# Dependency names per xT tile, and the final LayerNorm staged in scratch with stores on ScalarE's queue

### Which function is being tuned?

```python
proj = x @ w_in
q, k, v, g, cb, cc, cx, gr, gc = jnp.split(proj, SPLIT_IDX, axis=-1)
...
m = jax.nn.sigmoid(gr) * r + jax.nn.sigmoid(gc) * c
h = layer_norm(DEEPNORM_ALPHA * x + m @ w_o, ln1_g, ln1_b)
a, b = jnp.split(h @ w_up, 2, axis=-1)
y = layer_norm(DEEPNORM_ALPHA * h + (jax.nn.silu(a) * b) @ w_down, ln2_g, ln2_b)
```

### What does the change do?

The name "xT" becomes one name per tile, and each projection names the tiles that it reads. The four scratch tensors become slices of one. In F2c the normalised rows go to a half of that scratch (tile t to half t mod 2) in place of xs0 or xs1, and the store of y is issued from ScalarE's queue, with semaphores of its own. The arithmetic is the same.

```diff
-        scr = [sb(f"scr{i}", (128, 512), F32) for i in range(4)]
+        scrT = sb("scr", (128, 2048), F32)
+        scr = [scrT[:, i * 512:(i + 1) * 512] for i in range(4)]
...
+            def xTn(tok0, ntok):
+                return [f"xT{t_}" for t_ in range(tok0 // 128, (tok0 + ntok) // 128)]
...
-                                 reads=[f"P{bk}"], writes=["xT"])
+                                 reads=[f"P{bk}"], writes=[f"xT{t}"])
...
-                                S.op("pe", f, reads=["W", "xT"], writes=[f"P{bk}"])
+                                S.op("pe", f, reads=["W"] + xTn(tok0, ntok), writes=[f"P{bk}"])
...
-                        S.op("pe", f, reads=["W", "xT"], writes=[f"P{bk}"])
+                        S.op("pe", f, reads=["W", f"xT{t}"], writes=[f"P{bk}"])
...
+                def stg(t):
+                    p_ = t % 2
+                    return scrT[:, p_ * 1024:(p_ + 1) * 1024], [f"scr{2 * p_}", f"scr{2 * p_ + 1}"]
+
                 def fin(t):
-                    sl = t % 2
-                    ln_b(f"xs{sl}", xsb[sl][:])
-                    S.dma("sp", f"xs{sl}", [(tiles[t]["y"], xsb[sl][:])], reads=[f"xs{sl}"])
+                    dst, names = stg(t)
+                    S.op("dve", lambda: nc.vector.tensor_tensor(out=dst, in0=dst, in1=lnp[0][:], op=ALU.mult),
+                         reads=names + ["lnp"], writes=names)
+                    S.op("dve", lambda: nc.vector.tensor_tensor(out=dst, in0=dst, in1=lnp[1][:], op=ALU.add),
+                         reads=names + ["lnp"], writes=names)
+                    S.dma("act", f"yo{t % 2}", [(tiles[t]["y"], dst)], reads=names)
...
-                    ln_a2(f"hh{t}", hh[:, t, :], f"xs{sl}", xsb[sl][:], t)
+                    dst, names = stg(t)
+                    c0 = 12 + 4 * (t % 8)
+                    S.op("dve", lambda: nc.vector.scalar_tensor_tensor(out=stat[:, c0 + 3:c0 + 4], in0=stat[:, c0:c0 + 1], scalar=-1.0,
+                                                                        in1=stat[:, c0 + 2:c0 + 3], op0=ALU.mult, op1=ALU.mult),
+                         reads=[f"mv{c0}", f"rstd{c0}"], writes=[f"nmr{c0}"])
+                    S.op("act", lambda: nc.scalar.activation(out=dst, in_=hh[:, t, :], func=AF.Identity,
+                                                             scale=stat[:, c0 + 2:c0 + 3], bias=stat[:, c0 + 3:c0 + 4]),
+                         reads=[f"hh{t}", f"rstd{c0}", f"nmr{c0}"], writes=names)
```

More of the change, by code:

```diff
@@ L590, in f @@
                                     return ins
-                                S.op("pe", f, reads=["W", "xT"], writes=[f"P{b0 + j}"])
+                                S.op("pe", f, reads=["W"] + xTn(tok0, ntok), writes=[f"P{b0 + j}"])
                             cxs = scr[0][:, 0:ntok]
@@ L661, in ph_B2 @@
                             S.op("pe", f_r, reads=["W", "goT"], writes=[f"P{b0}"])
-                            for j, src, rname in ((0, cvT, "cvT"), (1, xT, "xT"), (2, xT, "xT")):
+                            for j, src, rname in ((0, cvT, ["cvT"]), (1, xT, xTn(tok0, ntok)), (2, xT, xTn(tok0, ntok))):
                                 def f(j=j, src=src, tk=tk, b0=b0, ci=ci, ntok=ntok):
@@ L667, in f @@
                                     return ins
-                                S.op("pe", f, reads=["W", rname], writes=[f"P{b0 + 1 + j}"])
+                                S.op("pe", f, reads=["W"] + rname, writes=[f"P{b0 + 1 + j}"])
                             sa_, sb_ = (0, 1) if b0 == 0 else (2, 3)
```

### Where does the old version spend its time?

One profiled execution on the slowest core, in us unless ns is written; L12 is line 12 of the kernel. 1 busy time (PEld: TensorE's weight loads), 2 busy tenths in 40 slices (PEclk: granted clock), 3 DMA queues, 4 the chain that ended last, 5 costly groups with the idle time before them and its releaser, 6 DMA issues.

```text
span 2066.6 us, 29390 instructions; the slowest of 8 cores (2057.2 to 2066.6 us)
## 1 busy us (share of the span) xinstructions
PE 1717.1 (83%) x10186; PEld 1013.6 (49%) x10264; DVE 875.5 (42%) x1761; ACT 517.8 (25%) x1013; POOL 283.6 (14%) x402
## 2 busy tenths in 40 slices
PE   3888867897799758878999779976788898987997
PEld 2344434554466633433556446764334355644676
DVE  1544555224224734444632422473544363242247
ACT  0434341112211114444111221111444411122111
POOL 1011210111111101112111111110111211111111
PEclk9999999999799969999999989986999999998998
DMA  9366866795588763445688547964434767754793
GB/s 215 83 113 122 142 101 74 120 102 96 62 103 108 133 167 49 61 62 69 75 102 105 99 62 102 117 133 123 72 53 71 99 80 120 108 95 62 102 117 99
DMA packets 279587, 205.51 MB, mean 99 GB/s; under 512 B 5634, under 2 KB 260738, under 8 KB 279444
## 3 DMA queue, kind: packets, MB, share of 16 engines
q0 software_dynamic: 258576, 146.32, 55.5%
q1 hardware_dynamic: 20868, 57.32, 8.1%
HBM read 329.97 MB, written 19.96 MB: 169 GB/s over the span
## 4 chain that ended last, share of the span: by engine, by line
PE 65%; DVE 14%; issue 8%; ACT 6%; DMA 5%; POOL 1%; DVEq 0%; SPq 0%; ACTq 0%; POOLq 0%
PE P L785 17%; PE P L665 9%; PE P L588 7%; PE P L659 6%; PE P L423 6%; PE P L408 5%; PE P L803 5%; PE P L360 4%; DMA sb_xs<-xp 3%; PE P L525 2%; DVE sb_stat L689 2%; ACT sb_R L737 1%; DVE sb_og L447 1%; DVE sb_scr L616 1%; ACT sb_junk L548 1%
## 5 line engine op out<-in xcount | busy, mean ns | idle before, releaser
L785 PE MATMUL P<-sb_R,sb_W 128*128 128x384 bf16 (+2 forms) x2101 | 349.3, 329 | 13.1 <-DVE sb_R L742 12.3
L785 PEld LDWEIGHTS P<-sb_R,sb_W 128*128 128x128 bf16 x2112 | 208.7, 99 | 153.7 <-issue 18.8
L588 PE MATMUL P<-sb_R,sb_W 128*128 128x384 bf16 (+2 forms) x1145 | 197.1, 332 | 19.5 <-DVE sb_ub L577 16.3
L665 PE MATMUL P<-sb_R,sb_W 128*128 128x384 bf16 (+2 forms) x1152 | 195.2, 326 | 1.7 <-DVE sb_R L619 1.7
L793 DVE TENSOR_TENSOR sb_R<-P,sb_scr 128x384 bf16<-128x384 f32 (+2 forms) x132 | 73.6, 558 | 279.3 <-PE P L785 270.5
L803 PE MATMUL P<-sb_W,sb_R 128*128 128x256 bf16 x1584 | 173.6, 273 | 3.2 <-DVE sb_R L793 2.0
L803 PEld LDWEIGHTS P<-sb_W,sb_R 128*128 128x128 bf16 x1584 | 154.7, 98 | 22.5 <-issue 4.6
L588 PEld LDWEIGHTS P<-sb_R,sb_W 128*128 128x128 bf16 x1152 | 112.7, 100 | 102.8 <-issue 32.3
L89 POOL DMA_DIRECT2D sb_W<-w_in x108 | 95.8, 896 | 474.5 <-PE P L360 214.3
L360 PE MATMUL P<-sb_R,sb_W 128*128 128x384 bf16 (+2 forms) x764 | 148.2, 362 | 3.2 <-DVE sb_R L336 3.0
L665 PEld LDWEIGHTS P<-sb_R,sb_W 128*128 128x128 bf16 x1152 | 112.8, 98 | 76.7 <-issue 2.1
(11 more groups left out here) (97 smaller groups left out, 1933.6 us busy)
## 6 DMA issues: line engine op xcount, KB each, us to landing
sb_W<-w_in POOLq DMA_DIRECT2D x84, 512.0 KB, 11.6
sb_W<-w_up POOLq DMA_DIRECT2D x66, 512.0 KB, 8.1
sb_W<-w_in POOLq DMA_DIRECT2D x24, 1024.0 KB, 9.6
sb_W<-w_dn POOLq DMA_DIRECT2D x12, 1408.0 KB, 12.9
sb_xs<-xp SPq DMA_DIRECT2D x32, 512.0 KB, 6.5
sb_W<-w_ro POOLq DMA_DIRECT2D x12, 1024.0 KB, 11.8
sb_Ss<-sret SPq DMA_DIRECT2D x16, 512.0 KB, 7.7
ss_o<-sb_Ss SPq DMA_DIRECT2D x16, 512.0 KB, 3.5
```

The source lines that it names most:

```text
L588: ins = nc.tensor.matmul(P[bk][:, 0:ntok], wblk(wb, j)[:, kc, ci * 128: ci * 128 + 128], xT[:, kc, tk], start=(kc == 0), stop=(kc == 7))
L665: ins = nc.tensor.matmul(P[b0 + 1 + j][:, 0:ntok], wblk(wb, j)[:, kc, ci * 128: ci * 128 + 128], src[:, kc, tk], start=(kc == 0), stop=(kc ...
L785: ins = nc.tensor.matmul(P[b0 + ab][:, 0:ntok], wblk(wb, ab)[:, kc, ji * 128: ji * 128 + 128], hT[:, kc, tk], start=(kc == 0), stop=(kc == 7))
```

### How long did it take before?

| | |
|---|---|
| time, median of 2 runs | 2078.46 us (2070.99 to 2085.92) |
| time of the profiled execution | 2067.99 us |
| its span on the slowest core | 2066.6 us (all cores 2057.2 to 2066.6) |
| TensorE (PE) busy | 1717.1 us, 83% |
| VectorE (DVE) busy | 875.5 us, 42% |
| ScalarE (ACT) busy | 517.8 us, 25% |
| chain that ended last, by engine | PE 65%, DVE 14%, issue 8%, ACT 6%, DMA 5% |
| transposes of A0 (L326) | 83.3 us of TensorE idle time ahead of them, 76.2 of it ended by the load of x |

### What did the forecast say?

The borders between supertiles were taken as bound by a chain of stores and loads, not TensorE; 20 us saved at each, 40 in all, from 2071 to 2078 us gave 2035 us, range 2019 to 2053.

### Did it help?

The kernel now needs 2.1% less time.

| | before | after |
|---|---|---|
| time, median | 2071.57 us | 2030.03 us |
| ratio after to before | | 0.9788 (95% interval 0.9764 to 0.9811) |
| span of the profiled execution, slowest core | 2066.6 us | 2032.8 us |
| granted TensorE clock, mean, by core | 0.934 to 0.936 | 0.944 to 0.947 |
| TensorE (PE) busy | 1717.1 us | 1721.9 us |

The kernel is 2.1% faster, 41.5 us by the medians, and the interval lies on both sides of 2%. TensorE's work and the bytes are the same, so the time came out of waiting. A profile is of the run's slowest core: core 2 before, core 5 after, others in the experiments.

The account below looks back on a forecast made before the run.

Parts of the forecast that it names:

- the mechanism that the prediction named: At both supertile borders, x of tiles 0 and 1 and the cos/sin table land during the last down projection.
- The sum: At each border the projections start earlier, at about 735 in place of 755.16 us: 20 us each, 40 in all.
- the upper bound: Loads of x at the borders, sharing DMA engines with a weight load: at most 7.5 us each, from 4.6.
- the finer names: Per-tile names of xT ahead of the projections: only the wait for the last copy is saved, under 1 us.
- A row that was misread: At the first border, the 7.84 us store from 719.69 us was taken as storing the last normalised rows.
- The strongest doubt: ScalarE waiting at stores delays normalisations and copies about 1 us in 18 tiles: some 2095 us; over 2% slower, 0.03.

### Why was the prediction right, and where its terms were off?

**The main cause.** The change moves the first loads of the next supertile's x from behind the stores of y to underneath the last down projection. This is the mechanism that the prediction named. The proof is one wait: the whole change, with only the first load of x made to wait for the last stores again, took 2062 to 2064 us, against 2030.03 us without that wait and 2071.17 us for the kernel before. In the trace the time without a projection at the two borders between supertiles fell from 43.5 and 41.6 us to 23.7 and 23.8 us, means of eight cores: 37.6 us together, of 41.5 us measured.

**Two holds, neither of use to lift alone.** Before the change x was held twice: its buffers were still to be stored from, and its loads stood behind those stores in SyncE's queue (with the scratch they needed no store any more, and were still issued only at 722.90 us, right behind the last one). With the scratch but the stores on SyncE's queue the kernel took 2065.88 us; with ScalarE's queue but y in the x buffers, 2059.80 us; with the names alone, which both of these hold too, 2063.66 us. So beyond the names the scratch alone gave nothing that can be measured, the queue alone about 4 us (2.2 and 1.6 us at the two borders in the means of the cores, though the interval of its time overlaps that of the names), and both together 34 us. The Trainium skill ("DMA: Bandwidth & Descriptors", "Issuing engines are not separate DMA queues") says that DMAs issued from several engines run on the same 16 DMA engines, and that this saves only the time of issuing, usually small. The trace agrees on the engines: ScalarE's stores appear as a queue of their own, with 9.44 MB that SyncE's queue no longer carries (57.32 to 47.88 MB), both counted on the same 16 engines, and the bytes in all are the same (205.51 and 205.52 MB). On the saving the measurement decides: with y in scratch, moving the stores to the other queue was worth 36 us (2065.88 to 2030.03), because loads that were ready no longer stood behind stores that were not.

**The sum.** The prediction put the first projection of the second supertile at about 735 us in place of 755.16, and 20 us a border, 40 in all, for 2035 us; 2030.03 us were measured. It came at 733.59 us on the profiled core, and the borders gave 19.8 and 17.8 us in the mean of the cores. The transposes started at 709.62 and 714.92 us (predicted 710 and 715), and the last x landed at 731.61 us (predicted 731 to 734). The loads, taken as 4.6 to 7.5 us each, took 4.21 and 9.40 us where they were on the chain, so the upper bound was short by 2 us: that load ran beside the weight load issued at 718.79 us, which the prediction had counted, and beside the last store of y (724.49) and the LayerNorm parameters (from 724.44), which it had not. That the last x still landed in time is in part luck, since the short load made up for the long one.

**A term that was too small.** The prediction gave the finer names "next to nothing", under 1 us for the last copy. With the names alone the kernel gained 7.5 us by the medians, 0.41% by the ratio (interval 0.25 to 0.57%). At each of the three starts of a supertile the projections came 1.2 us sooner after the last transpose, because they no longer wait for the copy of the last tile; the first supertile was left out of the sum. Another 2.3 us are in the projections behind the two borders, which ran at the lower clock for a shorter time (2.0 and 1.3 us in place of 3.6 and 4.4); some 2 us stay open. In the whole change the borders gave 37.6 us in place of 40, the 1.2 us of the names at each among them. Beyond them the traces show 1.2 us at the first start and 1.3 us in shorter projections, neither of them in the sum: that the total fits better than the borders do is luck.

**A row that was misread.** The store of 7.84 us at 719.69 us was taken for that of the last rows. It is that of the tile before: the last store is issued just before 724.28 us, where the cos/sin table follows it in the queue. The sum did not rest on it, since it went from the end of the down projection to the first projection.

**The strongest doubt.** The way to a slower kernel that the prediction named was ScalarE waiting at each store, at 1 us in each of 18 tiles, which would give some 2095 us. ScalarE does wait there, but the normalisation was hardly held up: VectorE's part of it ended at 724.4 us on the core profiled after and at 723.7 us on the one before, both from a down projection that ended at about 710 us. What the wait does cost is small: ScalarE's copies of the new x come behind the last store, so tile 4's transposes waited for them until 726.19 us. Had that not been, tile 5's x would still have landed at 731.61 us.

**What is left.** Some 24 us a border remain, with two buffers refilled twice while TensorE transposes or waits. Whether more buffers would take them away was not tried.

### What carries over to other kernels?

When an engine sits idle ahead of a load, look for everything that stands between the load and its issue: the buffer's last reader and each instruction ahead of it in the same queue. Freeing one alone may show nothing, and what is then measured says little about both together. A load that is issued a few us earlier into a stretch where the DMA engines are full may land no sooner: here 2 to 3 us earlier moved the first transposes by at most 0.5 us. In the whole change the first load met full engines too (DMA share 0.80 to 1.07 from 680 to 710 us) and took 15.4 us, but it was issued 25 us ahead of its use.

### What did the runs show of the hardware that was not expected?

Issuing the first load of x 3.0 us earlier (counted from the end of the down projection), with scratch but the stores on SyncE's queue, did not make it land earlier: 12.46 us from issue to landing in place of 8.96. With the whole change but the wait put back, the first load was issued 7.1 us later still (731.07 us, the down projection ending at 709.30, against 722.90 and 708.25), took 4.34 us and let the transposes start 26.4 us behind the down projection, against 27.4. So in that stretch the moment of issue did not set the landing. It fits that the DMA engines did: with the scratch and SyncE's queue their share was 1.04 from issue to landing of that load, and with the wait put back it was 1.09 from 723 to 731 us and 0.62 in the 4.4 us that the load then took.

The gap also costs clock. Before the change the granted clock fell to 0.50 in the windows from 720 to 740 us, with TensorE idle up to 736.92 us; 0.50 is the lower of its two levels, 1.2 GHz. Eight transposes take 1.94 us there and 1.07 us in stretches at 1.00. (In the first supertile they take 1.94 us although the row shows 1.00; the runs do not show why.) The shorter gap gave little of this back behind it: after the change the clock is at 0.50 at the first projection too, and the first 64 took 12.0 and 11.7 us at the two borders, against 12.3 and 12.7 before (means of the eight cores). With the names alone, where the gap is nearly as long as before, they took 11.5 and 11.2 us, so the length of the gap is not what sets them.
